# Probabilities times values as fp32r products of high and low parts, in place of fp32 products

## The edit

The products of probabilities and values become fp32r products. The values are split once into high and low parts that stand side by side, so 128 columns of weights; the transposed probabilities are split into high and low parts, each multiplied with both. For tiles 4 to 7 the products of two units (two heads, same branch) are made together with 256 moving columns; earlier tiles move two or four heads of one unit. The result comes in two halves of the partitions, which are added. For every piece ACT now makes the high part and DVE, after it, the low part; before, each piece was copied once, by one of the two. The transposed probabilities have 3 slots in place of 2. The compressed branch is treated in the same way. Buffers are placed elsewhere, and x is read back from DRAM at another point.

```diff
+def split_o_dve(dve, st, stage):
+    for k in range(KC):
+        dve.wait_ge(st.h_hi, KC * stage + k + 1)
+        tiles = st.hhi[:, k, 0:TP].bitcast(F32).rearrange("p (i t) -> p i t", t=P)
+        dve.tensor_tensor(st.hlo[:, k, 0:TP].rearrange("p (i t) -> p i t", t=P), st.ot[:, :, k, :], tiles,
+                          ALU.subtract)
...
+    act.activation(st.vhl[:, :, :, :, 0:HD].rearrange("p b n g d -> p (b n g) d"),
+                   st.v[:, :, :, :].rearrange("p b n (g d) -> p (b n g) d", d=HD), ACT.Copy).then_inc(st.v_hi, 1)
...
+    dve.tensor_tensor(st.vhl[:, :, :, :, HD:P].rearrange("p b n g d -> p (b n g) d"),
...
+            pe.wait_ge(st.v_lo, 1)
...
-            for pc in range(plan.first[it], plan.upto[it]):
-                pe.wait_ge(st.pt_taken[pc % 2], pc // 2 + 1)
...
-                    ins = pe.matmul(out[half:half + HD, h % 4 // 2, :],
-                                    st.v[:, br, plan.first_block(it) + b, (h // 4) * HD:(h // 4 + 1) * HD],
-                                    pt[:, k * P:(k + 1) * P], start=False,
+        for x in both:
+            for pc in range(plan.first[x], plan.upto[x]):
+                pe.wait_ge(st.pt_taken[pc % 2], pc // 2 + 1)
...
+            for b in range(nb):
+                for part in range(2):
+                    if len(both) == 2:
+                        pt = st.pt[part][:, slots[0]:slots[1] + 1:slots[1] - slots[0], b * P:(b + 1) * P]
...
+                    ins = pe.matmul(out[:, (h % 4) * P:(h % 4 + nh) * P].rearrange("p (j t) -> p j t", j=nh),
+                                    st.vhl[:, br, plan.first_block(it) + b, g, :], pt, start=False,
...
-def take_pieces(eng, copy, st, plan, it, parity):
...
+def pt_high(act, copy, st, plan, it):
...
+    for pc in range(plan.first[it], plan.upto[it]):
+        act.wait_ge(st.pt_ready, pc + 1)
+        a, w = (pc - plan.first[it]) * 512, len(plan.pieces[pc]) * P
+        copy(st.pt[0][:, plan.slot(it), a:a + w], st.acc[:, 4 + pc % 2, 0:w]).then_inc(st.pt_hi[pc % 2], 1)
+
+def pt_low(dve, st, plan, it):
...
+    for pc in range(plan.first[it], plan.upto[it]):
+        dve.wait_ge(st.pt_hi[pc % 2], plan.highs[pc])
+        a, w = (pc - plan.first[it]) * 512, len(plan.pieces[pc]) * P
+        dve.tensor_tensor(st.pt[1][:, plan.slot(it), a:a + w], st.acc[:, 4 + pc % 2, 0:w],
+                          st.pt[0][:, plan.slot(it), a:a + w].bitcast(F32), ALU.subtract).then_inc(
+            st.pt_taken[pc % 2], 1)
...
 def act_attention(act, st, plan):
...
-        if plan.unit_at(n - 2):
-            take_pieces(act, copy, st, plan, plan.unit_at(n - 2), 1)
...
+                copy(st.osum[HD:P, group % 2, :], st.aux[0:HD, group % 2, :]).then_inc(st.o_half, 1)
...
+        if plan.unit_at(n - 2):
+            pt_high(act, copy, st, plan, plan.unit_at(n - 2))
...
 def dve_attention(dve, st, plan):
...
+            dve.wait_ge(st.o_half, i * NKV + g + 1)
...
+                ins = dve.tensor_tensor(st.ot[HD * odd:HD * odd + HD, i, 2 * g:2 * g + 2, :], low[:, odd],
+                                        high[:, odd], ALU.add)
...
         if plan.unit_at(n - 2):
-            take_pieces(dve, dve.tensor_copy, st, plan, plan.unit_at(n - 2), 0)
+            pt_low(dve, st, plan, plan.unit_at(n - 2))
...
+def sp_x_back(sp, st):
+
+    sp.wait_ge(st.h_ready, KC * 6)
     for k in range(KC):
-        if k == 6:
-
-            sp.wait_ge(st.pv_done, plan.upto[plan.first_unit[("p", 7, NKV - 1)]])
         sp.dma_start(st.x[:, k, :], st.x_spill[:, k, :]).then_inc(st.x_back[k], 16)
```

More of the change, by code:

```diff
@@ L177, in dve_split_x, with split_o_act @@
         ins.then_inc(st.h_ready, 1)
+def split_o_act(act, st):
+    for k in range(KC):
+        act.activation(st.hhi[:, k, 0:TP].rearrange("p (i t) -> p i t", t=P), st.ot[:, :, k, :], ACT.Copy)
+        act.activation(st.hhi[:, k, TP:T], st.o8[:, k, :], ACT.Copy).then_inc(st.h_hi, 1)
+def split_o_dve(dve, st, stage):
+    for k in range(KC):
+        dve.wait_ge(st.h_hi, KC * stage + k + 1)
+        tiles = st.hhi[:, k, 0:TP].bitcast(F32).rearrange("p (i t) -> p i t", t=P)
+        dve.tensor_tensor(st.hlo[:, k, 0:TP].rearrange("p (i t) -> p i t", t=P), st.ot[:, :, k, :], tiles,
+                          ALU.subtract)
+        dve.tensor_tensor(st.hlo[:, k, TP:T], st.o8[:, k, :], st.hhi[:, k, TP:T].bitcast(F32),
+                          ALU.subtract).then_inc(st.h_ready, 1)
 def sums_done(n):
@@ L824 @@
 KC_LOADS, VC_LOADS = 3, 5
+PT_SLOTS = 3
 def heads_at_once(i):
@@ L853, in schedule @@
             between.setdefault(1, []).append(("sel", i))
-        for n, unit in enumerate(units):
-            items += [unit] + between.get(n, [])
+        n_pairs = 2 if i >= 4 else 1
+        for n in range(0, len(units), n_pairs):
+            pair = units[n:n + n_pairs]
+            if n_pairs == 2 and sum(it[0] in ("u", "su") for it in items) % PT_SLOTS == PT_SLOTS - 1:
+                pair = pair[::-1]
+            for j, unit in enumerate(pair):
+                items += [unit] + between.get(n + j, [])
     return items
@@ L880, in __init__ @@
         self.group = {g: n for n, g in enumerate(self.groups)}
+        self.highs, n_highs = {}, [0, 0]
+        for it in self.units:
+            for pc in range(self.first[it], self.upto[it]):
+                n_highs[pc % 2] += it[0] == "u"
+                self.highs[pc] = n_highs[pc % 2]
+        self.together, self.call = {}, {}
+        calls = 0
+        for n, it in enumerate(self.units):
+            if it in self.call:
+                continue
+            both = (it,)
+            if it[0] == "u" and it[1] >= 4:
+                both = (it, self.units[n + 1])
+                assert it[1] == both[1][1] and it[3] == both[1][3] and it[2] // 2 == both[1][2] // 2
+            for x in both:
+                self.together[x], self.call[x] = both, calls
+            calls += 1
         self.first_unit = {self.group_key(it): it for it in reversed(self.units)}
@@ L922, in samples_at, with slot @@
         return self.index[("su", NS - 1, 1)] + 6
+    def slot(self, it):
+        return self.unit[it] % PT_SLOTS
     def group_at(self, n):
@@ L1047, in compressed @@
         for h in range(4):
-            pe.matmul(out[HD * (h % 2):HD * (h % 2) + HD, h // 2, :], st.vc_p[g][:, h * HD:(h + 1) * HD],
-                      st.q[:, i, g * P:(g + 1) * P], start=(h < 2), stop=False)
+            for part in range(2):
+                pe.matmul(out[:, h * P:(h + 1) * P], st.vc_p[:, g, h, :], st.pct[:, i, g, part, :],
+                          start=(h == 0 and part == 0), stop=False)
     def samples():
@@ L1071, in products @@
     def products(it):
+        both = plan.together[it]
+        if it != both[-1]:
+            return
         key = plan.group_key(it)
@@ L1075, in products @@
         out = out_of_group(st, group, key)
-        if plan.first_unit[key] == it:
-            if group >= 2:
-                pe.wait_ge(st.o_free, group - 1)
+        if plan.group_key(plan.first_unit[key]) == key and plan.first_unit[key] in both:
+            bank_free(st, pe, plan, group)
             if key[0] == "p":
                 compressed(key, out)
-        for pc in range(plan.first[it], plan.upto[it]):
-            pe.wait_ge(st.pt_taken[pc % 2], pc // 2 + 1)
[L1083 to L1088, removed]
-                    ins = pe.matmul(out[half:half + HD, h % 4 // 2, :],
-                                    st.v[:, br, plan.first_block(it) + b, (h // 4) * HD:(h // 4 + 1) * HD],
-                                    pt[:, k * P:(k + 1) * P], start=False,
[L1092 to L1105, removed]
@@ new lines, in products @@
+        for x in both:
+            for pc in range(plan.first[x], plan.upto[x]):
+                pe.wait_ge(st.pt_taken[pc % 2], pc // 2 + 1)
+        if it[0] == "u":
+            i, br = it[1], it[3]
+            h = min(x[2] for x in both)
+            g, nb = h // 4, plan.blocks(it)
+            last = plan.last_unit[key] in both
+            slots = [plan.slot(x) for x in sorted(both, key=lambda x: x[2])]
+            nh = len(both) * plan.n_heads(it)
+            for b in range(nb):
+                for part in range(2):
+                    if len(both) == 2:
+                        pt = st.pt[part][:, slots[0]:slots[1] + 1:slots[1] - slots[0], b * P:(b + 1) * P]
+                    else:
+                        pt = st.pt[part][:, slots[0], 0:nh * nb * P].rearrange("p (j k) -> p j k", j=nh)[
+                            :, :, b * P:(b + 1) * P]
+                    ins = pe.matmul(out[:, (h % 4) * P:(h % 4 + nh) * P].rearrange("p (j t) -> p j t", j=nh),
+                                    st.vhl[:, br, plan.first_block(it) + b, g, :], pt, start=False,
+                                    stop=(last and b == nb - 1 and part == 1))
+        else:
+            s, br = it[1:]
+            pt = st.ptf[:, plan.slot(it), :]
+            if br == 0:
+                pe.wait_ge(st.vc_in[s % 2], 16 * VC_LOADS * (s // 2 + 1))
```

(105 more changed lines are left out.)

68 lines of the change are left out of this document (41 added, 27 removed).

## What the kernel has to compute

```python
p_c = masked_softmax(s_c, m_c)                                   # compressed blocks of 32 rows
o_c = jnp.einsum('bqgrn,bngd->bqgrd', p_c.astype(vc.dtype), vc)
...
p_s = masked_softmax(s_s, m_s[:, :, :, None, :])                 # chosen blocks of 64 rows
o_s = jnp.einsum('bqgrk,bgqkd->bqgrd', p_s.astype(vg.dtype), vg)
...
p_w = masked_softmax(s_w, m_w)                                   # window of 512 rows
o_w = jnp.einsum('bqgrk,bkgd->bqgrd', p_w.astype(wr.dtype), wr[:, :, 1])
return gc[..., 0:1] * o_c + gc[..., 1:2] * o_s + gc[..., 2:3] * o_w
```

## Baseline

| what | value |
| --- | --- |
| time, median of 3 runs | 3307.54 us (3303.72 to 3315.10) |
| the profiled execution's own time, and its span | 3303.47 us, 3301.6 us |
| busy over the span: PE, DVE, ACT, POOL | 95%, 39%, 24%, 16% |
| first scores of attention; last product with values starts | 1556.7 us; 2408.2 us |
| busy of PE, DVE, ACT, POOL in 2000 to 2100 us | 92.82, 57.13, 36.95, 42.35 us |
| the same in 1600 to 1700 us, granted clock 0.79 | 83.95, 42.14, 38.77, 38.40 us |
| store of x (4368 KB) to DRAM, issue to landing | 17.3 us |

### One profiled run, no edit

How to read it: one execution, slowest core, us unless ns; L and a number is a source line. 1 busy time by engine, 2 the same in 40 slices (tenths; PEclk the granted TensorE clock), 3 DMA queues, 4 the chain that set the end, 5 groups by cost and what they waited for, 6 DMA issues and landing times.

```text
span 3301.6 us, 49089 instructions
## 1 busy us (share of the span) xinstructions
PE 3131.4 (95%) x20363; PEld 2930.6 (89%) x20363; DVE 1302.5 (39%) x1937; ACT 780.0 (24%) x1455; POOL 534.3 (16%) x348
## 2 busy tenths in 40 slices
PE   7999999999999989989888999999999999999999
PEld 7999999999999989978766777766798999999999
DVE  6234252233333243475355555552434333322332
ACT  3001021111111122332444333332322111111111
POOL 3221400000000050000344434441332000000000
PEclk9999999999999999989789999996999999999999
DMA  3111111111111123200000000002111111111112
GB/s 118 43 41 38 51 39 39 45 44 44 44 44 38 44 78 125 67 30 29 36 1 1 1 1 1 20 1 85 55 51 39 45 45 44 38 44 44 44 38 80
DMA packets 52579, 142.12 MB, mean 43 GB/s; under 512 B 8602, under 2 KB 23834, under 8 KB 50970
## 3 DMA queue, kind: packets, MB, share of 16 engines
q1 hardware_dynamic: 52442, 140.22, 12.5%
HBM read 125.53 MB, written 18.73 MB: 44 GB/s over the span
## 4 chain that ended last, share of the span: by engine, by line
PE 85%; DVE 6%; issue 3%; POOL 3%; ACT 2%; DMA 1%; SPq 0%; ACTq 0%; POOLq 0%; DVEq 0%
PE acc L114 59%; PE acc L515 6%; PE aux L1089 6%; PE acc L1040 3%; PE acc L1005 2%; POOL p L1241 2%; PE acc L1006 2%; PE aux L1102 1%; DVE hlo L175 1%; DVE hidlo L415 1%; DVE r L412 1%; PE aux L1049 1%; PE acc L979 1%; PE acc L980 1%; PE acc L1010 1%
## 5 line engine op out<-in xcount | busy, mean ns | idle before, releaser
L114 PE MATMUL acc<-hhi,whi 128*128 128x364 f32 x2496 | 555.8, 331 | 36.4 <-DVE hlo L175 18.0
L114 PE MATMUL acc<-hlo,whi 128*128 128x364 f32 x2496 | 555.0, 331 | 0.0
L114 PE MATMUL acc<-hhi,wlo 128*128 128x364 f32 x2496 | 554.9, 331 | 0.0
L114 PEld LDWEIGHTS acc<-hhi,whi 128*128 128x128 f32 x2496 | 436.3, 190 | 41.6 <-issue 17.8
L114 PEld LDWEIGHTS acc<-hhi,wlo 128*128 128x128 f32 x2496 | 437.6, 190 | 0.0
L114 PEld LDWEIGHTS acc<-hlo,whi 128*128 128x128 f32 x2496 | 436.4, 190 | 0.0
L96 ACT ACTIVATE whi<-raw 128x1024 fp32r<-128x1024 f32 x168 | 177.2, 1055 | 1007.3 <-PE acc L114 1007.3
L423 DVE TENSOR_TENSOR x<-acc,x 128x1092 f32<-128x1092 f32 x128 | 165.9, 1296 | 477.3 <-PE acc L114 477.3
L1241 POOL TENSOR_TENSOR p<-p,coef 128x640 f32<-128x640 f32 (+5 forms) x192 | 268.3, 1398 | 512.4 <-DVE coef L1411 502.8
L114 PE MATMUL acc<-hidhi,whi 128*128 128x364 f32 x1536 | 343.6, 332 | 6.5 <-DVE hidlo L415 6.5
L114 PE MATMUL acc<-hidlo,whi 128*128 128x364 f32 x1536 | 340.1, 330 | 0.0
(11 more groups left out here) (193 smaller groups left out, 3723.3 us busy)
## 6 DMA issues: line engine op xcount, KB each, us to landing
raw<-in_w_units_dram SPq DMA_DIRECT2D x168, 512.0 KB, 3.2
rraw<-in_w_rows_dram SPq DMA_DIRECT2D x10, 1024.0 KB, 4.8
x<-in_xT_dram SPq DMA_DIRECT2D x8, 546.0 KB, 8.4
x_spill<-x SPq DMA_DIRECT2D x1, 4368.0 KB, 17.3
x<-x_spill SPq DMA_DIRECT2D x8, 546.0 KB, 5.4
out_yT_dram<-x SPq DMA_DIRECT2D x8, 546.0 KB
cc<-in_cmp_pool_dram SPq DMA_DIRECT2D x16, 256.0 KB, 2.7
out_s_win_dram<-in_cache_win_dram SPq DMA_DIRECT2D x1, 3968.0 KB
```

Of the source, the lines that this page charges most:

```text
L114: ins = pe.matmul(st.acc[:, 3 * m_set + n, 0:PIECE], w[:, slot, c:c + P], h[:, k, n * PIECE:(n + 1) * PIECE], start=(k == 0 and n_pass == ...
```

## A guess before measuring

Attention, bound by PE before, was to be bound by a closed DVE-ACT ring of maximum, exponential, high part and low part. 3307 + 25 (attention) + 6 (value split) + 18 (late x) gave about 3356 us; predicted 3355, range 3290 to 3425 us.

## On the chip

Run time went up by 3.7%.

The changed kernel takes 3433.05 us (median of 4 runs, 3426.2 to 3434.08), the kernel before 3308.49 us in the same comparison: a ratio of 1.0371, 95% interval 1.0348 to 1.0393. It is slower by 124.6 us.

The account below looks back on a forecast made before the run.

Parts of the forecast that it names:

- sizing of attention: Attention, 852 us before: lengthened steps, less PE's earlier stalls and low clock, were put at 25 us more.
- The ring's bare sum: Attention: maximum, exponential, high part, low part in a closed circle, 0.82, 0.79, 0.60, 0.69 us plus about 0.3 us.
- PE's stalls and low clock: Early attention tiles: PE's old stalls and low clock, hidden by the DVE-ACT circle, offset longer steps; no separate size given.
- PE gains 110 to 140 us: Attention's products: PE's step falls by 0.8 us, giving back 110 to 140 us over 1056 pairs of head and block.
- The ring lasts 3.2 us for five blocks: Attention, units of five blocks: the closed DVE-ACT circle takes 3.2 us a step, where PE needed 2.8 us before.
- units of six and eight blocks: Attention, larger units: steps scaled to 3.6 and 4.5 us, against 3.4 and 4.3 us before.
- Around attention, 6 and 18 us: Splitting the values ahead of attention, about 6 us; x read back late, delaying DVE and PE's second projection unit, about 18 us.
- The strongest way to the other side: Attention: items between units let DVE and ACT catch up, half PE's gain survives, 3260 us; faster by over 0.3% had 0.17.

## Review

### Why the prediction was wrong

The prediction was 3355 us (3290 to 3425 us), slower; measured were 3433.05 us, slower. The direction and the mechanism held, the size did not: 47 us were forecast, 125 us measured. The step that failed is the sizing of attention, put at 25 us above its 852 us; in the trace it lasts 956.9 us, 105.3 us more. The ring's bare sum was taken as the whole step, the adding of the two halves had no term, and PE's stalls and low clock were credited against the longer steps; each of these is taken up below.

**Main cause.** The new products are bought with work on ACT and DVE that is placed so that the two engines wait for each other. In ACT's list the high part stands behind the exponential, in DVE's list the low part stands ahead of the next maximum. That closes a ring, and the cost of PE's products is no part of its length. Shown: with the high part moved ahead of the exponential, and nothing else, the changed kernel took 3395.44 us, 37.6 us less. The kernel before, with its old products but each piece copied by ACT and then again by DVE in that same order, took 3364.65 us, 53.5 us more; with ACT's copies ahead of the exponential it took 3333.21 us, so that 31.4 us are the order. A further part of the loss is work inside the ring: with the adding of the two halves of the result left out the changed kernel took 3389.51 us, 43.5 us less.

With the coefficient also moved ahead of the maximum the changed kernel took 3311.83 us: two moves in the lists, with every instruction kept, gave back 121 of the 125 us. The second move doesn't undo anything of the change, since the coefficient stands behind the maximum in the kernel before as well.

**PE gains 110 to 140 us.** A product instruction with 256 columns cost 0.12 us, as against 0.11 us for one with 128 before, and 1008 instructions replace 2112: about 110 us at full clock, the lower end. PE's busy time in attention fell by only 42 us, from 771 to 730 us, since more of it ran at the lower clock. The gain was rightly not put down as time. Two kernels with the ring closed show that nothing of it comes through: the changed one without the adding of halves has an attention of 910.8 us with PE busy for 703 us, the one with old products and double copies 911.1 us with PE busy for 786 us.

**The ring lasts 3.2 us for five blocks.** A plain step measured 3.15 us. But it was taken as the whole step. Over the 27 steps of tile 4 in which one unit follows another directly, the mean distance from maximum to maximum was 2.96 us before, where the prediction had 2.8, and 3.55 us after. For units of six and eight blocks the prediction scaled to 3.4 and 4.3 us before and 3.6 and 4.5 us after; such steps (13 and 14 of them) took 3.06 and 3.75 us before and 3.75 and 4.50 us after. So it had the old steps too long and their growth, 0.7 us, at 0.2 us.

What the ring's sum left out is everything else in the two lists: most of it was there before, and was hidden as long as PE set the pace. The item that was measured is the adding of the halves, one copy of 0.59 us on ACT and two adds of 0.43 us on DVE for each of 32 groups. It was in the diff and was given no term at all, and it is worth the 43.5 us. DVE's choice of blocks is another; at 1937.5 us the changed kernel's chain goes through it for some 2.4 us, between a low part and the next maximum. Its sum over the tiles was not measured by itself, nor was the new split of the compressed probabilities, eight subtractions for which DVE waited 15.5 us.

**PE's stalls and low clock are credited to the ring, since it hides them.** This credit failed. It was set against the longer steps, and it was not there. PE still waited 51.9 us for POOL's scaling (61 us before), and 156 us for low parts came on top. In attention PE stood idle for 227 us, before for 80 us, and the granted clock fell from 0.90 to 0.83, which is more time at 1.2 GHz and less at 2.4 GHz; in the slow stretch at 1959.8 us one of the new products took 0.21 us in place of 0.12 us. The section "What's actually happening" of the page "TensorE: Matmul & The Clock Gate" in the Trainium skill says that the clock gate has a full and a half rate and goes by how busy the engine has been lately; these rows agree in direction.

**Around attention, 6 and 18 us.** Their sum of 24 us held, with 9.2 and 14.9 us measured, in part by luck. PE waited 6.3 us for the split values where it had waited 1.9 us for ACT before, and about 5 us more were lost ahead of that, which the prediction had no term for and whose cause stays open. The part behind the last product grew by 14.9 us, with 10.86 us of the chain in the DMA of x.

**The strongest way to the other side** was that the ring isn't closed in practice and half of the products' gain survives. In the trace it is closed. When it is opened by the high part alone, a second loop takes over that the prediction didn't see: the transposes of a unit wait for POOL's scaling, that waits for DVE's coefficient, and that stands behind the maximum of the next unit, 2.54 us from one to the other. PE's wait for POOL rose from 51.9 to 116.5 us. This loop is in the kernel before as well, and so is no cost of the change; it caps what the change could gain. Making the coefficient first was worth 83.6 us once the ring was open. Whether it would be worth as much with the ring closed, or in the kernel before, was not tried.

**The sum, after the fact.** By the profiled executions, attention grew from 851.6 to 872.7 us with every piece copied by both engines on the old kernel, to 911.1 us with ACT's copies behind the exponential, stayed there (910.8 us) with the new products, and came to 956.9 us with the adding of halves. With 9.2 us ahead of it and 14.9 us behind it that is the whole difference of 129.4 us between the two profiled spans. By the medians the same steps are 22, 31.4 and 43.5 us. Single executions vary by some us, and the terms were measured in different kernels, so the near equality in the middle is good to some us and no better.

A kernel with the high part first and each unit's products made by themselves took 3401.10 us, against 3395.44 us with the products in pairs. PE's products cost more there, so this shows that spreading them gains nothing on balance, and not that the pairs are free. The kernel with both moves keeps the pairs and is as fast as the kernel before.

### What to carry to other kernels

When PE is made faster in a pipeline over several engines, write down each engine's list for one step and look for circles through two lists. Such a circle has a length of its own, to which other instructions in the two lists are added, small ones at the end of a group too: here 1.36 us for each of 32 groups. The page "Trainium Architecture — The Big Picture" of the Trainium skill says, in "Inside one NeuronCore", that each engine has its own instruction stream and that they are synchronized through semaphores only; the two kernels here that differ in nothing but the place of instructions in ACT's and DVE's lists, 3433.05 and 3311.83 us, show how much hangs on what stands behind what. Work that a result is waiting for (a part of an older unit, a small coefficient) goes ahead of the work of the newest unit, and only with that order is the gain of the faster engine to be judged.

### What the runs showed of the hardware that was not expected

A share of busy time near one half did not mean that there was room. DVE was busy for 220 of 400 us before (1800 to 2200 us) and for 244 us with every piece copied by ACT and again by DVE, ACT's copies ahead of the exponential, and still the time rose by 22 us. And the products with 256 columns, whose 128x128 weights are loaded anew each time, follow each other at 0.12 us, those with 128 columns of fp32 and 128x64 weights at 0.11 us. When the fp32r products were made with 128 columns, with 128x128 weights as well, they followed each other at 0.11 us: half the columns saved a hundredth of a microsecond.
